# Normalising from a host-transposed copy of the input in phase 1 of a hybrid GLA/gMLP block

## The edit

The host adds a feature-major copy `xT` of the input, one tile of [128 features, 8 x 256 tokens] f32 (1 MB) for each step. The token-major rows are still read, through a single tile `xt`, and only for the sums of squares; the second `sumsq` moves behind the decay logarithms. The 256 reciprocal roots are stored to memory as 8 bytes per partition, read back broadcast to all 128 partitions (`rsB`, 128 KB), and VectorE multiplies `xTn` with them in place in one f32 operation over 128 x 2048. ScalarE then applies scale and shift per feature, 8 operations of 128 x 256, and writes `hT`. The transposes of x and the evacuation on VectorE are gone, and so is the wait of `fm(d, Wqk, h, 0)`.

```diff
+    xT_d = din("xT", [NST, 128, 8 * ST])
+    rss = nc.dram_tensor("s_rs", [NST, ST], F32, kind="Internal").ap()
-        xts = sb(top, "xt", [128, 2, D], F32)
+        xt = sb(top, "xt", [128, D], F32)
+        xTn = sb(top, "xTn", [128, 8, ST], F32)
+        rsB = sb(top, "rsB", [128, ST], F32)
-        xn = sb(top, "xn", [128, 2, D], BF16)
 # sp_setup
+            e.dma_start(out=flat(xTn), in_=xT_d[st1(0)[1]]).then_inc(xT_ld, 16)      # behind the eight w_ada loads
 # sp_phase1
+            def x_load(q, k):
+                e.wait_ge(a_sq, 2 * q + k if q >= 2 or k else 1)
+                e.dma_start(out=xt[:], in_=xrows(st1(q)[1], k)).then_inc(x_ld[k], 16)
+            def xT_load(q):
+                e.wait_ge(a_h, q)
+                e.dma_start(out=flat(xTn), in_=xT_d[st1(q)[1]]).then_inc(xT_ld, 16)
+            def rs_store(q):
+                e.wait_ge(a_ss, q + 1)
+                e.dma_start(out=rss[q].rearrange("(p k) -> p k", k=2), in_=ss[q % 2][:]).then_inc(st_rs, 16)
+            def rs_load(q):
+                e.wait_ge(st_rs, 16 * (q + 1))
+                if q >= 1:
+                    e.wait_ge(d_xn, q)
+                e.dma_start(out=rsB[:], in_=rss[q:q + 1, :].broadcast_to([128, ST])).then_inc(ld_rs, 16)
             for s in range(NST + 1):
+                if s + 1 < NST:
+                    x_load(s + 1, 1)
...
                     e.dma_start(out=prs[g], in_=flat(prodT)).then_inc(st_pr, 16)
+                if s + 1 < NST:
+                    rs_store(s + 1)
                 if s + 2 < NST:
-                    e.wait_ge(d_xn, s + 2)
-                    x_load(s + 2)
+                    x_load(s + 2, 0)
+                if s + 1 < NST:
+                    rs_load(s + 1)
...
                 if s + 1 < NST:
+                    if s + 2 < NST:
+                        xT_load(s + 2)
                     ht_store(s + 1)
 # pe_phase1
-                    e.wait_ge(a_u, 2 * s + 1)
-                    if s + 1 < NST:
-                        trans_h(s + 1)
...
-                    if s + 1 < NST:
-                        e.wait_ge(d_h, s + 2)
                     fm(d, Wqk, h, 0).then_inc(p_q, 1)
 # act_phase1
+            def h_make(q):
+                seq = st1(q)[0]
+                e.wait_ge(d_xn, q + 1)
...
+                for kc in range(8):
+                    ins = e.activation(out=hT[q % 2][:, kc, :], in_=xTn[:, kc, :], func=AF.Identity,
+                                       scale=G1T[:, kc, seq:seq + 1], bias=SHT[:, kc, seq:seq + 1])
+                ins.then_inc(a_h, 1)
             for s in range(NST):
                 if s + 1 < NST:
-                    sumsq(s + 1)
+                    sumsq(s + 1, 0)
...
                     if s + 1 < NST:
+                        sumsq(s + 1, 1)
                         rstd(s + 1)
...
                         e.activation(out=G[n][:], in_=P[(b, a)[n]][:, :], func=AF.Silu).then_inc(a_zm, 1)
+                    if s + 1 < NST:
+                        h_make(s + 1)
 # dve_phase1
             def norm_x(q):
-                e.wait_ge(a_ss, q + 1)
-                if q >= 1:
-                    e.wait_ge(p_h, q)
-                for k in range(2):
-                    ins = e.tensor_scalar(out=xn[:, k, :], in0=xt[k], scalar1=ss[q % 2][:, k:k + 1], scalar2=None,
-                                          op0=ALU.mult)
-                ins.then_inc(d_xn, 1)
+                e.wait_ge(xT_ld, 16 * (q + 1))
+                e.wait_ge(ld_rs, 16 * (q + 1))
+                xv = xTn[:].rearrange("p c (k t) -> p c k t", k=2)
+                e.tensor_tensor(out=xv, in0=xv, in1=rsB[:].rearrange("p (t k) -> p k t", k=2).unsqueeze(1).broadcast_to(
+                    [128, 8, 2, 128]), op=ALU.mult).then_inc(d_xn, 1)
-                    if s + 1 < NST:
-                        h_evac(s + 1)
```

More of the change, by code:

```diff
@@ L119, in build_program @@
         egb = sb(top, "egb", [128, NST, 16], F32)
-        xts = sb(top, "xt", [128, 2, D], F32)
-        xt = [xts[:, k, :] for k in range(2)]
+        xt = sb(top, "xt", [128, D], F32)
+        xTn = sb(top, "xTn", [128, 8, ST], F32)
+        rsB = sb(top, "rsB", [128, ST], F32)
         scT = sb(top, "scT", [128, 8, NSEQ], F32)
@@ L129, in build_program @@
         x_ld = [sem("x_ld%d" % i) for i in range(2)]
+        xT_ld, st_rs, ld_rs, a_sq = sems("", "xT_ld st_rs ld_rs a_sq")
         def st1(q):
@@ L179, in build_program @@
         ones32 = Sb[0][:].bitcast(F32)[:, 0:128]
[L181 to L186, removed]
+        (p_ra, p_vs, p_kt, p_zf, p_zb, p_kv, p_u, p_v, p_zm, p_sg, p_q, p_k, p_gt) = sems(
+            "p_", "ra vs kt zf zb kv u v zm sg q k gt")
+        (a_ss, a_vs, a_kt, a_ex, a_ln, a_s, a_u, a_lr, a_E, a_eg, a_zm, a_v, a_h) = sems(
+            "a_", "ss vs kt ex ln s u lr E eg zm v h")
+        (d_ra, d_kb, d_kf, d_q, d_bn, d_xn, d_T, d_Ts, d_sc, d_vsn, d_sp, d_sg, d_gz, d_ga, d_gt) = sems(
+            "d_", "ra kb kf q bn xn T Ts sc vsn sp sg gz ga gt")
         g_init, a_fold = sems("", "g_init a_fold")
@@ L204, in has_kv @@
             return k == 0 or q % PER != PER - 1
-        qk2 = flat(xts).bitcast(BF16).rearrange("p (k n) -> p k n", k=4)
+        qk2 = flat(xTn).bitcast(BF16).rearrange("p (k n) -> p k n", k=4)
         vb2 = vb[0]
@@ L212, in build_program @@
         xt2 = [G[0][:], G[1][:], gu[:, 0, :], gu[:, 1, :]]
-        fg = flat(xn).bitcast(F32)
+        fg = xt
         S1 = flat(C[0]).bitcast(BF16)[:, 0:D]
@@ L264, in load_qk @@
             else:
-                e.wait_ge(d_xn, NST)
+                e.wait_ge(a_h, NST)
             e.dma_start(out=flat(qk2), in_=qks[s]).then_inc(ld_qk, 16)
@@ L294, in sp_setup @@
                 if kc == 5:
-                    for k in range(2):
-                        e.dma_start(out=xt[k], in_=xrows(st1(0)[1], k)).then_inc(x_ld[k], 16)
+                    e.dma_start(out=xt[:], in_=xrows(st1(0)[1], 0)).then_inc(x_ld[0], 16)
+                    e.dma_start(out=G[0][:], in_=xrows(st1(0)[1], 1)).then_inc(x_ld[1], 16)
+            e.dma_start(out=flat(xTn), in_=xT_d[st1(0)[1]]).then_inc(xT_ld, 16)
             e.dma_start(out=bada2, in_=b_ada[0:1, 0:2 * D].broadcast_to([2, 2 * D])).then_inc(ld_c, 16)
@@ L327, in ht_store @@
             def ht_store(q):
-                e.wait_ge(d_h, q + 1)
+                e.wait_ge(a_h, q + 1)
                 e.dma_start(out=hts[st1(q)[1]], in_=flat(hT[q % 2])).then_inc(st_hT[q % 2], 16)
@@ L341, in w_load @@
                 e.dma_start(out=flat(slot), in_=wst[w]).then_inc(ld_w2[k], 16)
-            e.wait_ge(d_xn, 1)
-            x_load(1)
+            rs_store(0)
+            x_load(1, 0)
+            rs_load(0)
+            xT_load(1)
             ht_store(0)
@@ L409, in sp_phase2 @@
             load_pr(e, 0)
-            e.wait_ge(p_h, NST)
+            e.wait_ge(a_ss, NST)
             e.dma_start(out=fg[:], in_=fin_g[0:1, :].broadcast_to([128, D])).then_inc(ld_fg, 16)
@@ L544, in z @@
                 return ins
[L546 to L552, removed]
             def sg(pr, n):
@@ L562, in pe_phase1 @@
             e.wait_ge(ld_id, 16)
-            trans_h(0)
             pe_mod(e)
@@ L571, in pe_phase1 @@
                         e.wait_ge(a_v, 2 * s)
-                    e.wait_ge(d_h, s + 1)
+                    e.wait_ge(a_h, s + 1)
                     for kc in range(8):
@@ L846, in act_phase1, with sumsq @@
         def act_phase1(e):
-            def sumsq(q):
-                if q >= 1:
-                    e.wait_ge(p_h, q)
-                for k in range(2):
-                    e.wait_ge(x_ld[k], 16 * (q + 1))
-                    own_a.mark(e.activation(out=xn[:, k, :], in_=xt[k], func=AF.Square, accum_out=ss[q % 2][:, k:k + 1]))
+            def sumsq(q, k):
+                if q >= 2:
+                    e.wait_ge(st_rs, 16 * (q - 1))
+                e.wait_ge(x_ld[k], 16 * (q + 1))
+                xk = G[0] if q == 0 and k == 1 else xt
+                e.activation(out=xk[:], in_=xk[:], func=AF.Square, accum_out=ss[q % 2][:, k:k + 1]).then_inc(a_sq, 1)
+            def h_make(q):
+                seq = st1(q)[0]
+                e.wait_ge(d_xn, q + 1)
+                if q >= 2:
+                    e.wait_ge(p_k, q - 1)
+                    e.wait_ge(st_hT[q % 2], 16 * (q // 2))
+                for kc in range(8):
+                    ins = e.activation(out=hT[q % 2][:, kc, :], in_=xTn[:, kc, :], func=AF.Identity,
+                                       scale=G1T[:, kc, seq:seq + 1], bias=SHT[:, kc, seq:seq + 1])
+                ins.then_inc(a_h, 1)
             def rstd(q):
-                e.wait_ge(own_a.sem, own_a.n)
+                e.wait_ge(a_sq, 2 * q + 2)
                 own_a.mark(e.activation(out=ss[q % 2][:], in_=ss[q % 2][:], func=AF.Ln, scale=1.0 / D, bias=EPS))
@@ L886, in act_phase1 @@
             e.wait_ge(g_init, 5)
-            sumsq(0)
+            sumsq(0, 0)
+            sumsq(0, 1)
             rstd(0)
+            e.wait_ge(m_tr, 2)
+            h_make(0)
```

(3 more changed lines are left out.)

## The program it belongs to

```python
h = rmsnorm(x, norm_g) * (1 + scale) + shift            # x (16, 2048, 1024) f32; shift, scale, gate from c
q, k, v, z_gla, ra_f, ra_b, u, vs, z_gmlp, m_gla, m_gmlp = split(h @ w_in)
o = gla_forward(q, k, v, decay(ra_f)) + gla_backward(q, k, v, decay(ra_b))      # chunks of 64, 4 heads
y_gla = (headnorm(o) * silu(z_gla)) @ w_br_gla
sg = per_group_matmul(gmlp_ws, layernorm(gelu(vs))) + gmlp_bs                   # chunks of 128 tokens, 8 groups
y_gmlp = (gelu(u) * sg * silu(z_gmlp)) @ w_br_gmlp
out = rmsnorm(x + gate * ((sigmoid(m_gla) * y_gla + sigmoid(m_gmlp) * y_gmlp) @ w_out), final_g)
```

## Where the time went without the edit

| what | value |
|---|---|
| median of 3 runs | 1744.05 us (1529.7 to 1747.08) |
| time of the profiled execution | 1528.46 us |
| span of its slowest core | 1526.9 us (cores 1521.1 to 1526.9), granted TensorE clock 0.980 |
| busy: PE, VectorE, ScalarE | 95%, 62%, 54% of the span |
| PE, 40 slices of 38 us | `7669999999999999999889999999999999999997` |
| VectorE, the same slices | `0437888898988788888624564445544446544454` |
| DMA share, the same slices | `9995557666665533217962442323434244331311` |
| DMA moved | 207.63 MB, mean 136 GB/s |

### One profiled run, no edit

The page is one execution under the profiler, slowest core; times in us unless marked ns, Lnnn a source line. Parts: engine busy times, 40 slices in busy tenths (PEclk is TensorE's granted clock), DMA queues, the critical chain, the costliest instruction groups (busy, mean ns, idle before and its releaser), DMA issues.

```text
span 1526.9 us, 29975 instructions; the slowest of 8 cores (1521.1 to 1526.9 us)
## 1 busy us (share of the span) xinstructions
PE 1457.4 (95%) x11468; PEld 1074.7 (70%) x11468; DVE 951.3 (62%) x1411; ACT 823.3 (54%) x1205; POOL 30.4 (2%) x61
## 2 busy tenths in 40 slices
PE   7669999999999999999889999999999999999997
PEld 1347777777777677777577777877778777787775
DVE  0437888898988788888624564445544446544454
ACT  1336666777777677766425544455444554444542
POOL 2000000000000000000000000000000000000000
PEclk9779999999999999999999999999999999999998
DMA  9995557666665533217962442323434244331311
GB/s 280 180 167 141 128 134 177 169 170 156 144 184 134 132 118 111 109 72 222 318 187 88 138 139 84 114 81 131 139 95 130 72 134 138 105 114 73 119 56 56
DMA packets 60733, 207.63 MB, mean 136 GB/s; under 512 B 7014, under 2 KB 9318, under 8 KB 54702
## 3 DMA queue, kind: packets, MB, share of 16 engines
q1 hardware_dynamic: 48448, 184.70, 37.0%
q0 software_dynamic: 12144, 21.01, 10.6%
HBM read 158.00 MB, written 79.18 MB: 155 GB/s over the span
## 4 chain that ended last, share of the span: by engine, by line
PE 67%; DVE 15%; DMA 6%; issue 6%; ACT 5%; another core or an unknown queue 1%; DVEq 1%; SPq 0%; ACTq 0%; POOL 0%; POOLq 0%
PE ps L671 29%; PE ps L660 14%; PE ps L535 11%; PE ps L528 5%; DMA W<-w_in 3%; DVE hT L1179 2%; DVE G L1195 2%; DMA W<-w_ada 2%; DVE T L1102 1%; DVE Cb L1129 1%; DVE Cf L1129 1%; DMA s_sb<-Sb 1%; ACT L908 1%; DVE qk L1119 1%; PE ps L803 1%
## 5 line engine op out<-in xcount | busy, mean ns | idle before, releaser
L535 PE MATMUL ps<-hT,W 128*128 128x256 bf16 x3072 | 352.5, 274 | 15.5 <-DMA W<-w_in 9.2
L535 PEld LDWEIGHTS ps<-hT,W 128*128 128x128 bf16 x3072 | 300.1, 98 | 65.6 <-issue 22.7
L528 PE MATMUL ps<-W,hT 128*128 128x512 bf16 x1024 | 235.5, 384 | 12.2 <-DMA W<-w_in 10.8
L671 PE MATMUL ps<-hT,W 128*128 128x256 bf16 x2048 | 230.8, 274 | 2.2 <-DVE wsT L1324 1.7
L671 PEld LDWEIGHTS ps<-hT,W 128*128 128x128 bf16 x2048 | 199.5, 98 | 31.6 <-issue 8.1
L1377 DVE SCALAR_TENSOR_TENSOR qk<-qk,ps 128x1024 f32<-128x1024 f32 x32 | 39.1, 1222 | 249.5 <-PE ps L671 249.5
L528 PEld LDWEIGHTS ps<-W,hT 128*128 128x128 bf16 x1024 | 99.2, 99 | 127.0 <-issue 23.1
L660 PE MATMUL ps<-W,hT 128*128 128x512 bf16 x512 | 117.4, 383 | 0.8 <-DVE al4b L1278 0.8
L660 PE MATMUL ps<-W,vb 128*128 128x512 bf16 x512 | 117.7, 379 | 0.0
L671 PE MATMUL ps<-Cf,W 128*128 128x256 bf16 x1024 | 114.4, 273 | 0.0
L671 PEld LDWEIGHTS ps<-Cf,W 128*128 128x128 bf16 x1024 | 100.2, 98 | 11.6
(11 more groups left out here) (171 smaller groups left out, 2243.1 us busy)
## 6 DMA issues: line engine op xcount, KB each, us to landing
xt<-x SPq DMA_DIRECT2D x32, 512.0 KB, 5.9
s_qk<-qk SPq DMA_DIRECT2D x16, 1024.0 KB, 5.4
xt<-s_qk SPq DMA_DIRECT2D x16, 1024.0 KB, 6.7
W<-s_wst SPq DMA_DIRECT2D x6, 2048.0 KB, 15.4
W<-w_ada SPq DMA_DIRECT2D x8, 1024.0 KB, 17.4
W<-w_in POOLq DMA_DIRECT2D x4, 2048.0 KB, 51.9
s_hts<-hT SPq DMA_DIRECT2D x16, 512.0 KB, 3.3
s_v<-vb SPq DMA_DIRECT2D x16, 512.0 KB, 2.7
```

What stands on the lines that cost most here:

```text
L528: ins = e.matmul(P[pr][:, H[n]], lhsT=h[:, kc, k * 128:(k + 1) * 128], rhs=W[:, kc, H[n]], start=(kc == 0), stop=(kc == 7))
L535: ins = e.matmul(P[pr][:, m * ST:(m + 1) * ST], lhsT=W[:, kc, c0 + m * 128:c0 + (m + 1) * 128], rhs=h[:, kc, :], start=(kc == 0), stop=(kc ...
L671: ins = e.matmul(P[pr][:, m * ST:(m + 1) * ST], lhsT=W[:, kc, c0 + m * 128:c0 + (m + 1) * 128], rhs=h[:, kc, :], start=(kc == 0), stop=(kc ...
```

## Forecast, written ahead of the run

TensorE and the loop through VectorE and ScalarE were both taken to bind phase 1. From 1528.5 us, 12 us for fifteen steps and about 4 us of setup made 1544 us, between 1512 and 1574; within 2%: 0.70.

## Measured

New time over old: 1.166, so slower.

The changed kernel takes 1.166 times the time of before, with a 95% interval of 1.159 to 1.174: its profiled execution took 1779.89 us where that of before took 1528.46 us.

What follows compares the result with a forecast made beforehand.

Steps and rivals of the forecast that it cites:

- What bounds, and the gain: Phase 1: TensorE and the loop through VectorE and ScalarE both bind, step some 40.5 us; at most some 18 us return.
- the forecast's own other side: Phase 1: round trip under 4.5 us, VectorE never waits, TensorE keeps what it saves; 1513 us.
- The trip of 6.3 us: Phase 1 loop: store of the scales 1.8 us or more, load queued behind 512 KB of x; 6.3 us for both.
- The price of a wait: Phase 1: product ends 4.1 us later, SiLU slides 2.9 us, about 0.8 us a step lost, 12 us over fifteen.
- a round trip of 9 us: Phase 1: the scales' way through memory takes 9 us, behind the weight casts; about 1580 us.
- The setup: Setup, bound by DMA: the 1 MB of xT adds about 4 us.
- ScalarE's share: Phase 1: ScalarE's eight evacuations fall after the SiLU, where it waits for TensorE.

## Review

### Why the prediction was wrong

The main cause: the 256 reciprocal roots of a tile go to memory as 128 pieces of 8 bytes side by side, and VectorE has to wait until they have landed and come back. In the changed kernel that wait is 258.8 us in 16 waits, against 250.9 us by which phase 1 grew; that the two are so close is in part chance, since some of each wait falls into slack and the slower clock comes on top. Without the trip (scales set to one, all else as changed) the kernel took 1511.9 us; the kernel before with nothing but the trip added took 1748.4 us. Writing the same pieces 512 bytes apart brought the changed kernel from 1778 to 1615 us. By the start of phase 2 the account is: 989.0 us as changed, 825.7 with the pieces apart, 726.5 without the trip, 738.1 before. So 163 us go to the neighbouring pieces, 99 us to the trip as such, and 12 us come back from the rest of the change. The run with the pieces apart reads memory that was not just written; with rows of 512 bytes, which are read back, phase 2 began at 837.6 us, so up to 12 of the 163 us may be due to that.

1. **What bounds, and the gain: right.** The forecast called TensorE and the loop through VectorE and ScalarE about equally long and put the most that could return at some 18 us, with 4 us of loss in the setup. Without the trip the undisturbed step fell from 40.5 to 39.2 us and the kernel to 1511.9 us; the forecast's own other side, with a trip too short to matter, was 1513 us. That it agrees to a microsecond is partly luck: of the 16.5 us by which the span fell, 11.6 lie in phase 1 and the rest in phase 2, which the change does not touch.

2. **The trip of 6.3 us: this term failed.** The forecast priced the store by the kernel's first load, 8 KB in 1.8 us, and the load by the 512 KB of x ahead of it, and so 6.3 us for both. In the changed kernel the medians are 10.6 us for the store and 6.9 us for the load. Two reasons were open. Standing in the queue was the smaller one: with the trip issued ahead of all larger transfers the store still took 7.2 us and the span was 1706 us. And it vanished with the other: with 512 bytes per partition the span was 1624 us in either order. What was missed is the shape of the store. One quiet step, with no weight casts, shows it in the changed kernel (SyncE's issues, and the view by windows, whose columns are stretch, length, busy us of PE, its weight loads, VectorE, ScalarE and GpSimd with counts, PE clock, DMA share, GB/s):

```profile
807.49 0.32 SPq L326 DMA_DIRECT2D s_rs<-ss  x1
807.90 0.39 SPq L318 DMA_DIRECT2D xt<-x  x1
815.42 0.32 SPq L332 DMA_DIRECT2D rsB<-s_rs  x1
```

```profile
807.00:811.00 4.00, 4.00 (x32) 2.92 (x31) 3.23 (x7) 3.88 (x6) 0.00 (x0) 1.00 2.02 35
811.00:815.00 4.00, 4.00 (x30) 2.72 (x29) 0.00 (x0) 2.58 (x3) 0.00 (x0) 1.00 0.00 0
```

   1 KB is in flight with a 512 KB load right behind it, and the store lands 7.8 us after its issue. A packet is booked where it starts, hence the share of 2.02 in the first row; in the second no packet starts. By the trace's list of packets the 128 pieces are recorded within 0.2 us, at 808.3 to 808.5 us. Then none starts from 810.3 to 817.1 us, while 16 packets of x, 4 KB each, hang for 7.0 to 7.6 us; the packets of x after them take 0.16 us. With the pieces 512 bytes apart a quiet step has the store at 719.2 us and the load of the scales at 721.6: it lands in 2.3 us, with the same load of x behind it. Over the last four steps the store took 5.6 to 10.2 us as changed, 3.2 to 4.2 us issued ahead of the load of x, and 1.4 to 2.3 us with the pieces apart. The Trainium skill, "DMA: Bandwidth & Descriptors", section "Anatomy of one DMA — SWDGE (gpsimd) path", puts the fixed cost of a transfer that GpSimd issues at about 2 us, most of it the receipt of the write. The 2.3 us of this store, which SyncE issues, agree, the 7.8 us do not. Its section "Specifications" says that transfers under 512 B are done by read-modify-write. That alone does not carry the loss: pieces of 8 bytes apart land in 4.8 us (median) and pieces of 512 bytes in 4.5.

3. **The price of a wait: too low.** The forecast let a trip of about 5.5 us pass free and had a longer one cost its own length only; a round trip of 9 us was to give about 1580 us. (By its own figures, a slide of 2.9 us less the 1.94 us that the multiplication had waited, the loss was 0.96 us a step and not 0.8, or 14 us in place of 12.) The kernel without the trip shows a slack of about 4 us: the root is ready at 662.8 us, the product could start at 666.8 at the latest. With the pieces apart the two medians add up to 8.7 us, and the kernel took 1615 us. Root to product took 10.0 us in a step of 47.9 us there, so about 6 us beyond the slack came to 8.7 us more than the 39.2 us of a step without trip. The rest fits the clock, a term that the forecast put at nothing. TensorE had been busy at a granted 1.00; after 5.98 us of idleness the clock stands at 0.61 over the next 6.7 us, by my estimate 2.6 us of work lost (0.39 of 6.7). The 16 small products take 1.87 us in place of 1.06, and the 512-wide ones after them are slowed as well.

4. **The setup: the trip there was left out.** The forecast gave the 1 MB of transposed input about 4 us. Without the trip the second tile begins 6 us later than before (133.2 for 127.1 us), so that term was nearly right. With the trip the second tile begins 49 us later, and the first one already 50 (107.1 for 57.1 us). The first store lands after 42.9 us, and VectorE's program has the scaled product ahead of the modulation, so TensorE waits 55.5 us for it. Here the queue is the larger part: with the pieces apart that store still took 27.3 us, behind the loads of the setup. The second trip holds up the bias table and with it TensorE for 26.0 us in the same way, but this adds nothing: from the first tile to the second it is 68.9 us as changed and 70.0 before, where TensorE waits 20.0 us in that stretch for its weights to arrive.

5. **ScalarE's share: right.** The forecast had the eight evacuations fall behind the SiLU, where ScalarE had waited for TensorE. They take 4.0 us a step and do; the kernel without the trip has them all and is not slower.

What stays open: why 128 neighbouring pieces hold each other up, and the transfers around them, while separate ones don't; whether the stores of the other cores are part of it was not tried. Keeping the trip off the path altogether (scales made a step earlier) was not tried either.

### What to carry to other kernels

A value that goes through memory between two engines costs the landing of a store and of a load, in this kernel about 9 us a step by the medians even with a good shape, in a loop with 4 us of slack; price it from transfers of the same kind in the loaded stretch, not from a lone one. Look at the shape of a small store: 1 KB as 128 pieces side by side (10.6 us) was slower than 64 KB as 128 rows (4.5 us), and it delayed the transfers around it. Before adding a wait to an engine that runs in order, read what stands behind it in its program, in the setup too.

### What the runs showed of the hardware

- 128 pieces of 8 bytes in 1 KB of memory landed in 10.6 us (median), 128 pieces of 8 bytes 512 bytes apart in 4.8 us, 128 pieces of 512 bytes in 4.5 us, at the same place of the same queue. With the first, the 512 KB loads of the rows of x took 12.0 us, with the others 7.9 and 7.2 us, without any store of scales 8.6 us; and in a quiet step no packet of the core's DMA started for 6.8 us behind it.
- After TensorE had idled for 6 us the granted clock was 0.61 over the next 6.7 us, after 17 us of idleness 0.70; in the kernel without the trip, where TensorE was busy for 86.7 of 87 us, it stayed at 1.00.
